# Prompt attention's value products as two 16-bit products with one stationary block for both key-value parts

### What does this kernel compute?

```python
# per query block of 128, per branch
s = q @ k.T - slope * distance          # masked
e = exp(s - max(s)); p = e / sum(e)
o = g_cmp * (p_cmp @ v_cmp) + g_slc * (p_slc @ v_slc) + g_win * (p_win @ v_win)
```

### Which lines change?

The values are split once, ahead of the stage, into a 16-bit high part and a 16-bit remainder; for each key-value head both lie side by side in one block of 128 columns (high in the head's own 64 columns, low in the other 64). Each group of turned weights is split as well: ScalarE writes the high part times 1024, then VectorE the remainder from PSUM. TensorE multiplies the block with the high and then the low part, 16 bits each, into all 128 rows of bank 6. One half of the rows is the product with the high values, the other half with the low values; ScalarE copies the second half across, VectorE adds the two and writes `mix`. `by_pool` returns False, so all weighting stays on VectorE.

```diff
+        PT = halves(reg(23992, 2048)).rearrange("p (t s n) -> p t s n", t=4, s=2)
+        VP = halves(reg(10320, 2048)).rearrange("p (c t g n) -> p c t g n", c=2, t=NC, g=2)
...
+            act.wait_ge(kl_here, 12)
+            for g in range(2):
+                part = slice(64 * g, 64 * g + 64)
+                for c, values in enumerate((VSL, VWN)):
+                    act.activation(VP[:, c, :, g, part], values[:, :, part], ACT.Copy).then_inc(vh_here, 1)
+                act.activation(VPC[0:NCP, g, part], VCP[0:NCP, part], ACT.Copy).then_inc(vh_here, 1)
...
             def heads_out(m):
...
+                other = slice(64 - 64 * half, 128 - 64 * half)
                 act.wait_ge(pv_full, m + 1)
-                act.activation(mix[rows, HA + j:HA + j + 2, i * P:(i + 1) * P],
-                               PS[rows, 6, 0:2 * P].rearrange("p (a b) -> p a b", b=P), ACT.Copy).then_inc(pv_free, 1)
+                act.activation(OTHER[rows], PS[other, 6, 0:2 * P], ACT.Copy, scale=1 / PRODUCT).then_inc(oth_here, 1)
...
-                    act.activation(PT[:, turn % TURNED, 0:cols], PS[:, TURN_BANKS[turn % 3], 0:cols], ACT.Copy
-                                   ).then_inc(t_free, 1)
+                    act.activation(PT[:, turn % TURNED, 0, 0:cols], PS[:, TURN_BANKS[turn % 3], 0:cols], ACT.Copy,
+                                   scale=PRODUCT).then_inc(th_here, 1)
...
+            def heads_sum(m):
+                i, j, half = units[2 * m]
+                rows = slice(64 * half, 64 * half + 64)
+                dve.wait_ge(oth_here, m + 1)
+                dve.scalar_tensor_tensor(mix[rows, HA + j:HA + j + 2, i * P:(i + 1) * P],
+                                         PS[rows, 6, 0:2 * P].rearrange("p (a b) -> p a b", b=P), 1 / PRODUCT,
+                                         OTHER[rows].rearrange("p (a b) -> p a b", b=P), ALU.mult, ALU.add).then_inc(pv_free, 1)
+            def low_part(m, g):
+                i = units[2 * m][0]
+                turn = group_at[m] + g
+                cols = 2 * P * len(blocks(i)[2 * g:2 * g + 2])
+                dve.wait_ge(th_here, turn + 1)
+                dve.scalar_tensor_tensor(PT[:, turn % TURNED, 1, 0:cols], PS[:, TURN_BANKS[turn % 3], 0:cols], PRODUCT,
+                                         PT[:, turn % TURNED, 0, 0:cols], ALU.mult, ALU.subtract).then_inc(t_free, 1)
...
             for m in range(len(units) // 2):
+                if m:
+                    heads_sum(m - 1)
                 biased(2 * m + 3)
                 weighted(2 * m + 2)
-                biased(2 * m + 4)
-                weighted(2 * m + 3)
+                count = groups[units[2 * m][0]]
+                for g in range(count):
+                    if g == count // 2:
+                        biased(2 * m + 4)
+                    low_part(m, g)
+                    if g == count // 2:
+                        weighted(2 * m + 3)
+            heads_sum(len(units) // 2 - 1)
...
-                        ins = pe.matmul(PS[rows, 6, 0:2 * P], v, p, start=(g == b == 0), stop=(2 * g + b == len(bl) - 1),
-                                        skip_group_check=True)
+                            v = VP[:, ("slc", "win").index(kind), t, half, :]
+                        out = PS[:, 6, 0:2 * P]
+                        pe.matmul(out, v, high, start=(g == b == 0), stop=False, skip_group_check=True)
+                        ins = pe.matmul(out, v, low, start=False, stop=(2 * g + b == len(bl) - 1), skip_group_check=True)
```

More of the change, by code:

```diff
@@ L225, in program @@
         SS = [reg(17080 + n * 1728, 1728) for n in range(4)] + [xf[:, n * 1728:(n + 1) * 1728] for n in range(2)]
-        PT = reg(23992, 4, 4 * P)
+        PRODUCT = 1024.0
+        OTHER = reg(26608, 2 * P)
         NG, DG, RG = (reg(26552 + 18 * n, 6, 3) for n in range(3))
@@ L246, in program @@
         KY = halves(reg(8256, 2048)).rearrange("p (c g n) -> p c g n", c=2, g=2)
+        PT = halves(reg(23992, 2048)).rearrange("p (t s n) -> p t s n", t=4, s=2)
+        VP = halves(reg(10320, 2048)).rearrange("p (c t g n) -> p c t g n", c=2, t=NC, g=2)
+        VPC = halves(reg(28736, P)).rearrange("p (g n) -> p g n", g=2)
         CX, CY = (halves(v).rearrange("p (g n) -> p g n", g=2) for v in (xf[:, 4096:4160], reg(28608, 64)))
@@ L310, in program @@
         kl_here = sem("kl_here")
+        vh_here = sem("vh_here")
+        vl_here = sem("vl_here")
+        th_here = sem("th_here")
+        oth_here = sem("oth_here")
+        pw_pool = sem("pw_pool")
         qh_here = sem("qh_here")
@@ L443, in program, with by_pool, weigh_turn @@
         SCORES, TURNED = 6, 4
+        def by_pool(n):
+            return False
+        def weigh_turn(n):
+            return sum(by_pool(k) == by_pool(n) for k in range(n))
         TURN_BANKS = (4, 5, 7)
@@ L1461, in _ @@
                                                      ALU.mult, ALU.subtract).then_inc(ql_here, 1)
+                    dve.wait_ge(vh_here, 6)
+                    for g in range(2):
+                        part, to = slice(64 * g, 64 * g + 64), slice(64 - 64 * g, 128 - 64 * g)
+                        for c, values in enumerate((VSL, VWN)):
+                            dve.tensor_tensor(VP[:, c, :, g, to], values[:, :, part], VP[:, c, :, g, part], ALU.subtract
+                                              ).then_inc(vl_here, 1)
+                        dve.tensor_tensor(VPC[0:NCP, g, to], VCP[0:NCP, part], VPC[0:NCP, g, part], ALU.subtract
+                                          ).then_inc(vl_here, 1)
             wait_full(dve, U_S + 7)
@@ L1502, in weighted @@
                     dve.tensor_tensor(rg, rg, gate, ALU.mult).then_inc(rg_here, 1)
+                if by_pool(n):
+                    return
                 dve.wait_ge(rg_here, n + 1)
@@ L2036, in second @@
                 bl = blocks(i)
-                rows = slice(64 * half, 64 * half + 64)
                 def values(g):
@@ L2043, in values @@
                         pe.wait_ge(pv_free, m)
+                    if g == m == 0:
+                        pe.wait_ge(vl_here, 6)
                     for b, (kind, t, _) in enumerate(bl[2 * g:2 * g + 2]):
-                        p = PT[:, turn % TURNED, 2 * b * P:2 * (b + 1) * P]
+                        high, low = (PT[:, turn % TURNED, n, 2 * b * P:2 * (b + 1) * P] for n in range(2))
                         if kind == "cmp":
-                            v, p = VCP[0:NCP, rows], p[0:NCP]
+                            v, high, low = VPC[0:NCP, half, :], high[0:NCP], low[0:NCP]
                         else:
-                            v = (VSL if kind == "slc" else VWN)[:, t, rows]
-                        ins = pe.matmul(PS[rows, 6, 0:2 * P], v, p, start=(g == b == 0), stop=(2 * g + b == len(bl) - 1),
-                                        skip_group_check=True)
-                    return ins
-                pe.wait_ge(pw_here, 2 * m + 2)
+                            v = VP[:, ("slc", "win").index(kind), t, half, :]
+                        out = PS[:, 6, 0:2 * P]
+                        pe.matmul(out, v, high, start=(g == b == 0), stop=False, skip_group_check=True)
+                        ins = pe.matmul(out, v, low, start=False, stop=(2 * g + b == len(bl) - 1), skip_group_check=True)
+                    return ins
+                for n in (2 * m, 2 * m + 1):
+                    pe.wait_ge(pw_pool if by_pool(n) else pw_here, weigh_turn(n) + 1)
                 for g in range(groups[i]):
```

### Where does the old version spend its time?

One profiled execution on the slowest core, in us unless ns is written; L12 is line 12 of the kernel. 1 busy time (PEld: TensorE's weight loads), 2 busy tenths in 40 slices (PEclk: granted clock), 3 DMA queues, 4 the chain that ended last, 5 costly groups with the idle time before them and its releaser, 6 DMA issues.

```text
span 2921.7 us, 47262 instructions
## 1 busy us (share of the span) xinstructions
PE 2741.7 (94%) x18103; PEld 1823.3 (62%) x18103; DVE 1270.4 (43%) x2097; ACT 1150.8 (39%) x1593; POOL 352.8 (12%) x530
## 2 busy tenths in 40 slices
PE   5888898997999998999999999899998999999997
PEld 3667666655555564666666666566665666666664
DVE  8254454324555636444444122532336444443123
ACT  4664654322666724444444111211124444443111
POOL 0320303323000000111111000011100111111000
PEclk9899999999999999999999999999999999999999
DMA  3222223363000031111111111111111111111111
GB/s 131 79 73 63 67 64 121 105 187 110 1 1 1 4 112 37 51 50 50 50 50 53 64 49 41 44 50 50 51 44 37 52 49 49 50 50 64 53 54 59
DMA packets 113483, 173.19 MB, mean 59 GB/s; under 512 B 16993, under 2 KB 83922, under 8 KB 112978
## 3 DMA queue, kind: packets, MB, share of 16 engines
q1 hardware_dynamic: 92610, 150.90, 16.1%
q0 software_dynamic: 3792, 12.58, 1.3%
q10 hardware_dynamic: 16960, 8.16, 1.0%
HBM read 161.47 MB, written 14.30 MB: 60 GB/s over the span
## 4 chain that ended last, share of the span: by engine, by line
PE 78%; DVE 8%; SPq 6%; ACT 4%; issue 3%; DMA 1%; ACTq 0%; DVEq 0%
PE PS L1726 61%; PE PS L2050 5%; PE PS L2064 2%; ACT xT L823 2%; SPq L534 2%; SPq L537 2%; DVE R L1184 2%; PE PS L1706 2%; PE PS L1759 1%; PE PS L2021 1%; PE PS L1827 1%; DVE hT L1189 1%; PE PS L2022 1%; SPq L464 1%; SPq L459 1%
## 5 line engine op out<-in xcount | busy, mean ns | idle before, releaser
L1726 PE MATMUL PS<-hT,R 128*128 128x344 f16 x10152 | 1487.3, 310 | 6.1 <-DVE R L510 4.9
L1726 PEld LDWEIGHTS PS<-hT,R 128*128 128x128 f16 x10152 | 992.4, 98 | 498.4 <-DVE R L510 3.3
L510 DVE SCALAR_TENSOR_TENSOR R<-W,R 128x1024 f16<-128x1024 f32 (+1 forms) x186 | 248.5, 1336 | 964.2 <-ACT R L504 963.7
L504 ACT ACTIVATE R<-W 128x1024 f16<-128x1024 f32 (+1 forms) x186 | 206.5, 1110 | 923.6 <-PE PS L1726 919.3
L1726 PE MATMUL PS<-R 128*128 128x344 f16 x3276 | 478.2, 309 | 0.0
L1726 PEld LDWEIGHTS PS<-R 128*128 128x128 f16 x3276 | 320.2, 98 | 157.6
L1622 DVE SCALAR_TENSOR_TENSOR R<-R 128x1024 f32<-128x1024 f32 x96 | 123.3, 1285 | 79.3 <-ACT R L1127 78.0
L2050 PE MATMUL PS<-R 128*64 128x256 f32 (+1 forms) x592 | 155.0, 391 | 1.1 <-ACT R L1023 0.9
L823 ACT ACTIVATE xT<-xT 64x1024 f32<-64x1024 f32 x64 | 124.8, 1950 | 57.2 <-DMA xT<-cmp_t 56.0
L723 POOL COPY R<-R 128x2 f32 x88 | 19.4, 220 | 1035.8 <-ACT R L1126 1035.8
L1624 DVE SCALAR_TENSOR_TENSOR R<-R 128x1024 f32<-128x1024 f32 x96 | 123.3, 1285 | 13.6 <-DVE R L1623 12.3
(11 more groups left out here) (290 smaller groups left out, 2551.7 us busy)
## 6 DMA issues: line engine op xcount, KB each, us to landing
W<-wk SPq DMA_DIRECT2D x154, 512.0 KB, 3.4
W<-wdn SPq DMA_DIRECT2D x32, 704.0 KB, 4.0
xT<-cmp_t SPq DMA_DIRECT2D x256, 64.0 KB, 1.9
xT<-x SPq DMA_DIRECT2D x16, 516.0 KB, 7.3
o_y<-hT SPq DMA_DIRECT2D x6, 688.0 KB, 3.5
o_win_s<-state_win POOLq DMA_DIRECT2D x1, 4088.0 KB, 24.0
R<-s_hgrn POOLq DMA_DIRECT2D x4, 512.0 KB, 5.5
o_hgrn_s<-R ACTq DMA_DIRECT2D x4, 512.0 KB, 3.2
```

The costliest lines, as they stand in the source:

```text
L504: act.activation(to[:, n, 0, 0:width], W[:, n, 0:width], ACT.Copy, scale=UNIT).then_inc(wh_here, 1)
L510: dve.scalar_tensor_tensor(to[:, n, 1, 0:width], W[:, n, 0:width], UNIT, to[:, n, 0, 0:width], ALU.mult, ALU.subtract).then_inc(w_split, 1)
L1726: ins = pe.matmul(wide(u)[:, m, :], weights[half], src[:, other, m * TW:(m + 1) * TW], start=(first and half == other == 0), stop=(last an ...
```

### How long did it take before?

| what | value |
| --- | --- |
| time, median of 3 runs | 2917.19 us (2915.94 to 2918.55) |
| profiled execution, time | 2923.37 us |
| profiled execution, span | 2921.7 us |
| TensorE busy over the span | 2741.7 us (94%) |
| VectorE busy | 1270.4 us (43%) |
| ScalarE busy | 1150.8 us (39%) |
| GpSimd busy | 352.8 us (12%) |
| value products (L2050) in the chain that ended last | 5% of the span |
| turning (L2064) in that chain | 2% |

### What did the forecast say?

TensorE bounded prompt attention before; afterwards VectorE's 278 us of work plus 50 idle make about 328 us against 295, 32 us slower after allowing for the stage's ends: 2948 us, between 2910 and 2982.

### Faster or slower?

The kernel now needs 1.7% more time.

The changed kernel takes 2968.26 us (median of 4 runs, 2967.93 to 2970.25) against 2917.27 us: ratio 1.0174, 95% interval 1.0159 to 1.0189, so 51 us slower. The profiled execution took 2968.53 us with a span of 2966.8 us.

A forecast was written before the change was run, and what follows sets the result against it.

The forecast's parts named there:

- TensorE gives up about 69 us: Value products of prompt attention: 28 16-bit products per pair take 3.1 us instead of 6.4, about 69 us less in all.
- what ends last: Prompt attention before the change: TensorE busy in 284.8 of 295 us, VectorE in 169.4.
- VectorE gains about 109 us: Prompt attention: low parts add about 98 us and 32 sums 11, so VectorE's 169 us become about 278.
- VectorE then waits inside each pair's loop: Each pair: last low part, value products, ScalarE's copy, sum and next scores must pass before VectorE can bias again.
- TensorE's wait for the first low part of a pair: Each pair: TensorE waits for a low part standing behind one bias and one weighting; no separate size given.
- The idle time: VectorE in prompt attention: idle 2.5 us in large pairs, a little over 1 in small ones, some 50 us.
- The strongest way to the other side: TensorE and ScalarE run ahead, VectorE's 278 us set the stage, 17 less: 2900 us; chance of faster 0.15.
- ScalarE's load and the split of the values do not count: ScalarE's load hardly changes in prompt attention; splitting the values once fits in idle time before the stage.

### Why the prediction held, and the term that was too small

The kernel became 51 us slower (2917.27 to 2968.26 us). The forecast was 2948 us, between 2910 and 2982, with a chance of 0.75 for slower: direction and range held, and the middle was 20 us short. The main cause: the change gives VectorE the low half of every turned group of weights, 160 operations and 97.3 us, and puts them between TensorE's turning and its value products, in lists whose order makes VectorE and TensorE wait for each other in the middle of a pair of heads (for the four largest query tiles) and at the end of every pair. With these operations and TensorE's wait for them taken out the kernel took 2862.99 us, ratio 0.9803 (0.9777 to 0.9828) to the kernel before. With all the work kept and only its order changed (TensorE's scores issued ahead of the value products, VectorE's sum behind its bias) it took 2902.87 us, ratio 0.9953 (0.9938 to 0.9967).

*TensorE gives up about 69 us, and that does not shorten the stage.* The prediction had TensorE as what ends last before the change, and took 0.23 us down to 0.11 us for each product instruction of 256 columns. That price held at the high clock, where they start 0.11 us apart. The total did not come out as 69: with the low parts taken out TensorE is busy 211.9 us of a 260 us stage against 294.4 of 315 before, 83 us less, and the cause of the 14 us beyond the forecast stays open; in the changed kernel itself it is busy 258.3, only 36 less, as the granted clock of the stage fell from 0.99 to 0.86. With the low parts in place and one of the two products of each block left out the kernel took 2969.57 us, ratio 1.0164 against 1.0174, no different; the granted clock fell further, to 0.80.

*VectorE gains about 109 us.* It gained 102 (184.3 to 286.3 us in the stage). The 160 low parts took 97.3 us, where 98 were forecast from two forms of another operation that also reads PSUM; the 32 sums took 13.5 us, where 11 were forecast. The two add up to more than 102 because operations next to each other overlap a little.

*VectorE then waits inside each pair's loop.* This was the step that turned a forecast gain into a loss. The prediction named the end of a pair, from the last low part over the value products, ScalarE's copy and the sum to the next scores. There VectorE waits 33.6 us for the copy and 4.3 us for the scores, 37.9 in all. It also named TensorE's wait for the first low part of a pair, which stands behind one bias and one weighting: in a pair of the largest tile this is 3.17 us. It did not name what follows from it: TensorE's scores for a later pair stand behind that wait, and VectorE's next bias stands behind those scores. This second wait of VectorE, in the middle of 16 pairs, is 30.8 us.

*The idle time was put at some 50 us, and this term was too small.* The prediction set 278 us of work and 50 of idle time against 295 us before. The same stretch now lasts 347.7 us, with VectorE busy for 272 and idle for 76. So the work was 6 us too high and the idle time 26 too low, which is the 20 us by which the median missed. That the miss is not larger is in part luck: the wait that it named, at the pairs' ends, is 37.9 us and not 50, and the 30.8 us in the middle were not counted; the rest of the idle time is small pieces. A part of the wait in the middle is TensorE's clock, for which the prediction had put in nothing. Behind 3.17 us of idle the granted clock is at the lower of its two levels, 1.2 GHz (0.50 over 748.3 to 751.1 us), the scores take 2.9 us where scores of the same size took 1.5 at the high level, and VectorE waits 3.04 us for them. The Trainium skill, "TensorE: Matmul & The Clock Gate", section "HAM oscillation — how this bites in real kernels", describes this pattern for waits on DMA: each burst of products behind such a wait starts at the low clock again. This trace shows it for a wait on VectorE, with 0.83 granted over 740 to 780 us where the kernel before had 1.00; it does not follow every wait, as behind 1.17 us of idle at the end of the same pair the products start 0.11 us apart. With 435 unread products put where TensorE waits, the granted clock of the stage rose from 0.86 to 0.95, the waits in the middle of the pairs fell from 30.8 to 17.1 us, and the kernel took 10 us less, 2958.05 us. With the middle scores ahead of the value products instead those waits went altogether, the ones at the pairs' ends grew from 37.9 to 49.2 us, and the kernel took 2948.25 us.

*The strongest way to the other side was 2900 us, with VectorE hardly idle.* It did not happen in this order of the lists, and it is what the other order gave: VectorE 283.8 us busy of 303, and 2902.87 us. So the arithmetic of loads was sound for both outcomes; the order of the lists decides between them.

*ScalarE's load and the split of the values do not count.* ScalarE was busy 213.4 us in the stage, 211.5 before. The six copies and six subtractions ahead of the stage left no mark on the chain.

The low parts and the order cannot be priced apart. With the other order and without the low parts the kernel took 2847.66 us, ratio 0.9754 (0.9732 to 0.9775). So the low parts cost 108 us of the time in the given order and 58 us in the other; the order costs 65 us with them and 14 us without (all from the ratios to the kernel before, each good to some 10 us).

### What carries over to other kernels?

When work moves to an engine that had room, compare two sums: its load after, and the loop of waits that a piece gets in the middle of another engine's chain. Here 286 us of work fitted into the old 315 us stage, and the stage still grew to 368, because a piece in an in-order list stood behind 3.7 us of other work, while the consumer held back what that engine needed next. Before giving up such a change, issue the consumer's independent work (here the next scores) ahead of the products that must wait: for the scores in the middle of a pair this gave 20 us, and with the scores at its end and VectorE's sum moved as well 65 us. Follow such a wait to its end: what stands behind the waiting products in the consumer's list may be what the other engine needs next.

### What did the runs show of the hardware?

- The granted clock of TensorE turned a wait of one engine into a longer one. 3.17 us of idle after a run of turnings were followed by products of 512 columns that started every 0.43 us (granted clock 0.50), against 0.22 us ahead of the turnings. Taking products away lowered the clock (0.80 in the stage with one product in place of two, 0.86 with two), and 296 products less gave no time at all; adding unread products raised it to 0.95 and the kernel took 10 us less.
- Two 16-bit products with 128 stationary columns cost less than one 32-bit product with 64, though they fill twice the columns: at the high clock 0.11 us for each of the two, with 256 columns, against two instructions of 0.23 us that the 32-bit product takes.
- VectorE was busy for 54.19 of 55 us across operations that take their input from two other engines, once what it takes was issued early enough; in the order of the change it was busy 40.68 us of the same stretch.
